# A forget-gate chain in two parts, an order of work per engine, and a layer norm's high parts first

**Profile.** The page is one execution under the profiler, slowest core; times in us unless marked ns, Lnnn a source line. Parts: engine busy times, 40 slices in busy tenths (PEclk is TensorE's granted clock), DMA queues, the critical chain, the costliest instruction groups (busy, mean ns, idle before and its releaser), DMA issues.

```text
span 1365.1 us, 19610 instructions
## 1 busy us (share of the span) xinstructions
PE 1311.1 (96%) x7423; PEld 1136.7 (83%) x7423; DVE 955.5 (70%) x1272; ACT 728.8 (53%) x995; POOL 154.2 (11%) x137
## 2 busy tenths in 40 slices
PE   8999999699999999999999999999998999999996
PEld 6888887587888888888898888888887987888884
DVE  6666676869766677666667677666669678787777
ACT  6444456765444455444567665444545453556662
POOL 2200002258200000000024410000004110000000
PEclk9999999799999999999999999999999999999998
DMA  8655543055666546555544256555623353455650
GB/s 282 219 189 194 199 147 131 34 148 172 216 195 196 187 155 214 186 185 190 179 155 155 93 187 211 194 193 184 185 93 94 96 180 124 147 192 193 206 184 31
DMA packets 165425, 229.24 MB, mean 168 GB/s; under 512 B 4027, under 2 KB 135354, under 8 KB 165248
## 3 DMA queue, kind: packets, MB, share of 16 engines
q1 hardware_dynamic: 163120, 221.33, 49.6%
q0 software_dynamic: 2160, 7.24, 1.8%
q10 hardware_dynamic: 96, 0.02, 0.0%
HBM read 227.52 MB, written 1.05 MB: 167 GB/s over the span
## 4 chain that ended last, share of the span: by engine, by line
PE 83%; DVE 10%; ACT 3%; issue 3%; POOL 1%; DMA 0%; SPq 0%; DVEq 0%; ACTq 0%
PE ps L428 28%; PE ps L435 15%; PE ps L374 12%; PE ps L375 11%; PE ps L376 11%; DVE w_lo L304 3%; POOL p_sb L1445 1%; PE ps L1358 1%; PE ps L658 1%; ACT w_hi L296 1%; PE ps L2181 1%; DVE h_both L694 0%; PE ps L1321 0%; PE ps L526 0%; ACT h_both L677 0%
## 5 line engine op out<-in xcount | busy, mean ns | idle before, releaser
L304 DVE TENSOR_TENSOR w_lo<-raw,w_hi 128x2048 fp32r<-128x2048 f32 x208 | 484.6, 2331 | 111.0 <-ACT w_hi L296 110.8
L428 PE MATMUL ps<-h_both,w_hi 128*128 128x512 f32 x1760 | 423.0, 392 | 4.4 <-DVE h_both L694 1.5
L296 ACT ACTIVATE w_hi<-raw 128x2048 fp32r<-128x2048 f32 x208 | 396.2, 1906 | 16.9 <-PE ps L376 15.4
L428 PEld LDWEIGHTS ps<-h_both,w_hi 128*128 128x128 f32 x1760 | 325.8, 188 | 70.9 <-DVE s_sb L883 2.1
L435 PEld LDWEIGHTS ps<-h_both,w_lo 128*128 128x128 f32 x1760 | 227.0, 191 | 9.5 <-DVE w_lo L327 0.3
L435 PE MATMUL ps<-h_both,w_lo 128*128 128x256 f32 x1760 | 230.8, 283 | 0.0
L877 ACT ACTIVATE s_sb<-ps 128x512 f32<-128x512 f32 x88 | 52.5, 596 | 231.3 <-PE ps L435 231.3
L374 PE MATMUL ps<-w_hi,gu_hi 128*128 128x512 f32 x400 | 156.6, 392 | 0.5 <-DVE w_lo L304 0.5
L375 PE MATMUL ps<-w_hi,gu_lo 128*128 128x512 f32 x400 | 156.4, 391 | 0.0
L376 PE MATMUL ps<-w_lo,gu_hi 128*128 128x512 f32 x400 | 155.9, 390 | 0.0
L883 DVE TENSOR_TENSOR s_sb<-ps,s_sb 128x512 f32<-128x512 f32 x88 | 60.7, 690 | 103.1 <-ACT s_sb L877 103.1
(11 more groups left out here) (337 smaller groups left out, 1672.9 us busy)
## 6 DMA issues: line engine op xcount, KB each, us to landing
raw<-in_ffn_w_up_dram SPq DMA_DIRECT2D x44, 1024.0 KB, 5.3
raw<-in_ffn_w_down_dram SPq DMA_DIRECT2D x44, 1024.0 KB, 4.8
raw<-in_ffn_w_gate_dram SPq DMA_DIRECT2D x43, 1024.0 KB, 5.3
raw<-in_w_up_dram SPq DMA_DIRECT2D x22, 1024.0 KB, 5.1
raw<-in_w_in_dram SPq DMA_DIRECT2D x14, 1024.0 KB, 5.3
raw<-in_odd_w_qkv_dram SPq DMA_DIRECT2D x12, 1024.0 KB, 5.1
raw<-in_w_down_dram SPq DMA_DIRECT2D x11, 1024.0 KB, 4.9
raw<-in_even_w_in_dram SPq DMA_DIRECT2D x4, 1024.0 KB, 5.2
```

The costliest lines, as they stand in the source:

```text
L296: act.activation(w_hi[slot][:, :], raw[slot][:, :], ACT.Copy).then_inc(w_hi_ready, 1)
L304: dve.tensor_tensor(w_lo[slot][:, :], raw[slot][:, :], w_hi[slot][:, :].bitcast(F32), ALU.subtract).then_inc(w_lo_ready, 1)
L428: pe.matmul(PS[:, bank, :], a[:, k, t * P:(t + 1) * P], h_both[:, :, k, :], start=k == 0, stop=False, skip_group_check=True)
```

**Old kernel.**

| | us |
|---|---|
| median of 3 runs | 1368.01 (1366.67 to 1370.88) |
| the profiled execution, its own time | 1366.93 |
| its span in the trace | 1365.1 |

**Task.**

```python
def odd_mixer(h, w_qkv, rel_bias, w_out, rows):          # 16 heads of 64
    q, k, v = jnp.split(h @ w_qkv, 3, axis=-1)
    ...
    return neighbourhood_attention(q, k, v, rel_bias, rows) @ w_out

x = _layer_norm(x, ln_emb_g, ln_emb_b)
proj = x @ w_in[l]
q_a, k_a, v_a, f_a, q_r, f_r, i_r, g_r = jnp.split(proj, SPLIT_POINTS, axis=-1)
logf_a = jax.nn.log_sigmoid((f_a + fox_f_bias[l])).transpose(0, 2, 1)
# _fox_attention: c = cumsum(logf); s = q k^T + c_i - c_j; causal; softmax; p v
o_a = _fox_attention(heads(q_a), heads(k_a), heads(v_a), logf_a)
...
# the recurrence: k_r from f_r, q through silu, scores with products of gates
o_r = _hgrn2_chunked(heads(silu(q_r)), heads(k_r), heads(i_r), heads(logf_r))
...
mix = jnp.concatenate([o_a, o_r], axis=-1) @ w_o[l]
x = _layer_norm(DEEPNORM_ALPHA * x + mix, ln_mix_g[l], ln_mix_b[l])
h = _causal_depthwise_conv(x @ w_up[l], conv_w[l], conv_b[l])
a, u = jnp.split(h, 2, axis=-1)
ffn = (jax.nn.gelu(a, approximate=False) * u) @ w_down[l]
```

**Modification.** First, the first units behind the two layer norms (`wide_unit_halves`, `feat_unit_halves`) take all products with `h_hi` of a half as soon as ScalarE has written it (`ready_hi`), and those with `h_lo` behind them; the transposes of the third and fourth quarter stand behind the low products. In the last network the 512-column product with both parts becomes two of 256 columns. Its norm turns into banks 4 to 7, and 4 filler products stand where 7 did. Second, the last three instructions of the forget-gate chain become a step of their own (`fox_decay`), three `split_lo` and several reads later on VectorE. And TensorE, ScalarE, VectorE and GpSimd each have an own list in the odd mixer. The arithmetic stays the same. In the `REC` list only the line with the new step is shown.

```diff
@@ -483,12 +483,22 @@
 
             slot = n % RING
             pe.wait_ge(w_lo_ready, n + 1)
+            a, b = feat_view(w_hi[slot]), feat_view(w_lo[slot])
             for half in range(2):
-                norm.ready(pe, 4 * half)
+                norm.ready_hi(pe, half)
                 ks = range(4 * half, 4 * half + 4)
                 for t in range(2):
-                    wide_hi(pe, slot, t, t, ks)
-                    last = wide_lo(pe, slot, t, t, ks)
+                    f = slice(t * P, (t + 1) * P)
+                    for k in ks:
+                        pe.matmul(PS[:, t, 0:S], a[:, k, f], h_hi[:, k, :], start=k == 0, stop=False, skip_group_check=True)
+                        pe.matmul(PS[:, t, 0:S], b[:, k, f], h_hi[:, k, :], start=False, stop=k == KC - 1,
+                                  skip_group_check=True)
+                norm.ready(pe, 4 * half)
+                for t in range(2):
+                    f = slice(t * P, (t + 1) * P)
+                    for k in ks:
+                        last = pe.matmul(PS[:, t, S:2 * S], a[:, k, f], h_lo[:, k, :], start=False, stop=k == KC - 1,
+                                         skip_group_check=True)
                     if half == 0:
                         norm.pe_turn(pe, 2 + t)
             last.then_inc(w_released, 1)
@@ -500,13 +510,18 @@
             pe.wait_ge(w_lo_ready, n + 1)
             a, b = feat_view(w_hi[slot]), feat_view(w_lo[slot])
             for half in range(2):
+                norm.ready_hi(pe, half)
+                for t in range(2):
+                    f = slice(t * P, (t + 1) * P)
+                    o = PS[:, bank, t * S:(t + 1) * S]
+                    for k in range(4 * half, 4 * half + 4):
+                        pe.matmul(o, a[:, k, f], h_hi[:, k, :], start=(t, k) == (0, 0), stop=False, skip_group_check=True)
+                        pe.matmul(o, b[:, k, f], h_hi[:, k, :], start=False, stop=False, skip_group_check=True)
                 norm.ready(pe, 4 * half)
                 for t in range(2):
                     f = slice(t * P, (t + 1) * P)
+                    o = PS[:, bank, t * S:(t + 1) * S]
                     for k in range(4 * half, 4 * half + 4):
-                        o = PS[:, bank, t * S:(t + 1) * S]
-                        pe.matmul(o, a[:, k, f], h_hi[:, k, :], start=(t, k) == (0, 0), stop=False, skip_group_check=True)
-                        pe.matmul(o, b[:, k, f], h_hi[:, k, :], start=False, stop=False, skip_group_check=True)
                         last = pe.matmul(o, a[:, k, f], h_lo[:, k, :], start=False, stop=k == KC - 1,
                                          skip_group_check=True)
                     if half == 0:
@@ -768,6 +783,10 @@
                         kk = 4 * half + k
                         m = pe.transpose(PS[:, self.banks[q], k * P:(k + 1) * P], self.src[:, tb, kk * P:(kk + 1) * P], ident)
                     m.then_inc(self.turned, 1)
+
+            def ready_hi(self, pe, half):
+
+                pe.wait_ge(self.hi, self.at * 4 + 2 * half + 2)
 
             def ready(self, pe, k):
 
@@ -1981,6 +2000,8 @@
                 dlink(dve, dve.tensor_tensor(f_m, f_m, f_a, ALU.subtract))
                 dlink(dve, dve.tensor_tensor_scan(f_c, ones, f_m, 0.0, ALU.mult, ALU.add))
 
+            def dve_decay(self, dve):
+
                 dve.tensor_scalar(fox_query, f_c, fox_col[2], fox_col[3], ALU.mult, ALU.add)
                 dlink(dve, dve.tensor_scalar(f_m, f_c, fox_col[0], fox_col[1], ALU.mult, ALU.add))
                 dve.tensor_tensor(fox_key, f_m.unsqueeze(1).to_broadcast([P, 4, S]),
@@ -2288,7 +2309,7 @@
         n_ffn1_1 = LateNorm(3, first_unit["ffn1_1"] + 1, 8, wides=3, **ffn_after_ffn)
         n_mix_1 = LateNorm(4, first_unit["odd_in"] + 1, 24, wides=4, **after_ffn)
         n_ffn2_1 = LateNorm(5, first_unit["ffn2_1"] + 1, 40, wides=5, **after_out)
-        n_emb, n_conv = Norm(0, first_unit["rec_in"] + 1, X), Norm(2, first_unit["conv_ffn"] + 1, X)
+        n_emb, n_conv = Norm(0, first_unit["rec_in"] + 1, X), Norm(2, first_unit["conv_ffn"] + 1, X, (4, 5, 6, 7))
         n_gated = Norm(1, None, XN, (2, 3, 2, 3))
         final_x = sem("final_x")
         mixed_x = sem("mixed_x")
@@ -2428,30 +2449,40 @@
 
         EVEN_GPSIMD = steps("banded_q1-0 v-0 axial-1 exp1-8 exp1-10 exp1-12 exp1-14")
 
-        ODD = steps("split_hi-2 split_lo-2 unit-0 split_hi-3 split_lo-3 unit-1 split_hi-4 split_lo-4 unit-2 "
-                    "scores-0 max-0 split_hi-5 exp-0 split_lo-5 unit-3 split_hi-6 split_lo-6 unit-4 turn-0 split_hi-7 hi-0 lo-0 split_lo-7 unit-5 "
-                    "scores-1 max-1 split_hi-8 exp-1 split_lo-8 unit-6 values-0 out_hi-0 turn-1 "
-                    "scores-2 out_lo-0 max-2 hi-1 split_hi-9 lo-1 exp-2 split_lo-9 unit-7 values-1 out_hi-1 turn-2 "
-                    "scores-3 out_lo-1 max-3 hi-2 split_hi-10 lo-2 exp-3 split_lo-10 unit-8 values-2 out_hi-2 turn-3 "
-                    "scores-4 out_lo-2 max-4 hi-3 split_hi-11 lo-3 exp-4 split_lo-11 unit-9 values-3 out_hi-3 turn-4 "
-                    "scores-5 out_lo-3 max-5 hi-4 split_hi-12 lo-4 exp-5 split_lo-12 unit-10 split_hi-13 split_lo-13 unit-11 values-4 out_hi-4 turn-5 "
-                    "scores-6 out_lo-4 max-6 hi-5 lo-5 exp-6 first-0 values-5 out_hi-5 turn-6 "
-                    "scores-7 out_lo-5 max-7 hi-6 lo-6 exp-7 out-0 values-6 out_hi-6 turn-7 hi-7 out_lo-6 lo-7 "
-                    "out-1 values-7 out_hi-7 out_lo-7 out-2 out-3")
+        ODD_TENSOR = steps("unit-0 unit-1 unit-2 scores-0 unit-3 unit-4 turn-0 scores-1 unit-5 unit-6 values-0 scores-2 "
+                           "turn-1 unit-7 values-1 scores-3 turn-2 unit-8 scores-4 values-2 turn-3 unit-9 scores-5 values-3 "
+                           "turn-4 unit-10 unit-11 values-4 turn-5 scores-6 first-0 scores-7 values-5 turn-6 out-0 values-6 "
+                           "turn-7 out-1 values-7 out-2 out-3")
+
+        ODD_SCALAR = steps("split_hi-2 unit-0 split_hi-3 unit-1 split_hi-4 split_hi-5 unit-2 exp-0 unit-3 split_hi-6 "
+                           "split_hi-7 hi-0 unit-5 exp-1 split_hi-8 hi-1 split_hi-9 exp-2 unit-6 unit-7 out_hi-0 hi-2 exp-3 "
+                           "split_hi-10 out_hi-1 hi-3 exp-4 unit-9 out_hi-2 split_hi-11 split_hi-12 hi-4 split_hi-13 unit-10 "
+                           "out_hi-3 exp-5 unit-11 hi-5 out_hi-4 exp-6 out_hi-5 hi-6 exp-7 out_hi-6 out-0 hi-7 out-1 "
+                           "out_hi-7 out-2 out-3")
+
+        ODD_VECTOR = steps("split_lo-2 unit-0 unit-1 split_lo-3 max-0 unit-2 split_lo-4 split_lo-5 exp-0 unit-3 split_lo-6 "
+                           "max-1 unit-5 exp-1 lo-0 split_lo-7 max-2 lo-1 split_lo-8 unit-6 exp-2 split_lo-9 unit-7 out_lo-0 "
+                           "max-3 lo-2 exp-3 max-4 split_lo-10 exp-4 lo-3 out_lo-1 unit-9 out_lo-2 split_lo-11 lo-4 max-5 "
+                           "unit-10 split_lo-12 out_lo-3 exp-5 unit-11 split_lo-13 lo-5 max-6 exp-6 out_lo-4 max-7 out_lo-5 "
+                           "lo-6 exp-7 out_lo-6 lo-7 out-0 out_lo-7 out-1 out-2 out-3")
+
+        ODD_GPSIMD = steps("unit-0 unit-1 unit-2 exp-0 unit-3 exp-1 exp-2 unit-6 unit-7 exp-3 exp-4 unit-10 exp-5 unit-11 "
+                           "exp-6 exp-7")
 
         ODD_NEEDS = {("scores", 0): 2, ("scores", 2): 4, ("values", 0): 5, ("scores", 4): 7, ("values", 4): 8, ("scores", 6): 10}
...
-                    "level-0 split_hi-7 split_lo-7 second-5 level_mm-0 level-1 level_read-0 first-6 scores-0 max-0 exp-0 "
...
+                    "mm128-0 read128-0 level-0 split_hi-7 split_lo-7 fox_decay-0 second-5 level_mm-0 level-1 "
...
@@ -2565,7 +2596,7 @@
                 else:
                     m.then_inc(bias_masked, 1)
             fox.pool_load(pool)
-            for what, n in ODD:
+            for what, n in ODD_GPSIMD:
                 if what == "unit":
                     odd_in.pool(pool, n)
                 else:
@@ -2633,7 +2664,7 @@
             n_ffn1_1.act(act)
             ffn1_1.act(act)
             n_mix_1.act(act)
-            for what, n in ODD:
+            for what, n in ODD_SCALAR:
                 if what == "unit":
                     odd_in.act(act, n, split=False)
                 elif what == "split_hi":
@@ -2724,7 +2755,7 @@
             n_ffn1_1.dve(dve)
             ffn1_1.dve(dve, following=n_mix_1)
             n_mix_1.dve(dve)
-            for what, n in ODD:
+            for what, n in ODD_VECTOR:
                 if what == "unit":
                     odd_in.dve(dve, n, split=False)
                 elif what == "split_lo":
@@ -2745,6 +2776,8 @@
                     split_lo(dve, rec_in.u0 + n)
                 elif what == "fox_chain":
                     fox.dve_chain(dve)
+                elif what == "fox_decay":
+                    fox.dve_decay(dve)
                 elif what == "gates":
                     rec.dve_gates(dve)
                 elif what == "diag_read":
@@ -2823,7 +2856,7 @@
```

(16 more changed lines are left out.)

**Predicted.** TensorE, busy 96% of the span, was taken to bound the kernel. 1368.0 less 1.9 (norms), 1.0 (forget gates) and 1.2 (odd mixer) gave 1363.9 us; keeping a little less, the forecast was 1364.2 us, range 1360.3 to 1368.0 us.

**Effect.** Change in run time: -0.27%.

The kernel after took 1364.26 us (median of 20 runs, 1360.44 to 1369.42) against 1367.58 us before (20 runs). The ratio is 0.9973, with an interval of 0.9962 to 0.9984: 3.7 us less by the ratio, 3.3 us by the medians.

A forecast was written before the change was run, and what follows sets the result against it.

The forecast's parts named there:

- the norms: First units behind two layer norms: starting at the high parts and three fewer fillers save 1.9 us in all.
- the forget gates: Third block's mixer: moving the decay back takes some 3 us off TensorE's wait for the silu; 1.0 us kept.
- the odd mixer: Odd mixer: engines with orders of their own start exps and splits sooner, 1.2 us gained; at most 2.9 us possible.
- The step that failed: Forget gates: 3.8 us of moved VectorE work gives TensorE a new wait at the first scores, leaving 1.0 us.
- the later stages are bound by TensorE: Stages behind the changed places: TensorE bounds them, so what it wins stays won.
- The failed step: Odd mixer: separate engine orders start exps and splits sooner, taking half of the named 2.4 us, 1.2 us.
- the named waits: Odd mixer: 2.4 us of TensorE's 2.9 us idle, mostly for GpSimd's scaled probabilities and the turned outputs.
- The other side that the prediction named: Odd mixer's fixed orders add some 3 us of wait behind a late exp, decay's gain lost: 1369.5 us; slower 0.08.

**Why the prediction came out right, and which of its terms did not.**

Predicted were 1364.2 us, from 1.9 us for the norms, 1.0 us for the forget gates and 1.2 us for the odd mixer. Measured were 1364.26 us against 1367.58 us, ratio 0.9973 (0.9962 to 0.9984). That the total came out within 0.1 us is luck: two terms were wrong and cancelled. The forget gates gave 2.4 us by the trace and not 1.0 us, and the odd mixer's lists made their stage 0.7 us longer and not 1.2 us shorter.

**The main cause is the moved decay.** With the last three instructions of the forget-gate chain put behind the seventh split and nothing else changed, the kernel took 1365.75 us beside 1368.23 us, ratio 0.998 (0.9965 to 0.9995). TensorE's wait for ScalarE's silu, which stood behind those instructions, fell from 3.39 to 0.78 us, and by the trace 2.4 us stayed won at the end of the mixer. In the kernel with the whole change the stretch from the third block's norm, first quarter turned, to the products behind the silu is 3.9 us shorter than before (38.40 against 42.27 us): 2.6 us of it are this wait, and 1.25 us are the norm's. The step that failed was that VectorE would give most of the gain back, as TensorE would find a new wait at the first scores. With this part alone the pause there grew by 0.1 us (0.49 against 0.35 us), and with the whole change it was as before (0.37 us). In the trace of the kernel after, the moved instructions, the read of the unit and the product behind it ran like this on VectorE, beside one instruction of GpSimd, and TensorE came to the bias of the first scores after all of them:

```profile
1049.27 2.63 POOL L2064 TENSOR_TENSOR qk_feat<-arena 128x1024 f32<-128x1024 f32 x1 [2.47 <-ACT arena L2180]
...
1050.07 1.98 DVE L2005 TENSOR_SCALAR xn_tok<-p_sb,consts 128x256 f32<-128x256 f32 x1
1051.97 0.40 DVE L2006 TENSOR_SCALAR p_sb<-p_sb,consts 128x256 f32<-128x256 f32 x1
1052.41 1.22 DVE L2007 TENSOR_TENSOR t_feat<-p_sb,consts 128x1024 f32<-128x1024 f32 x1
1053.55 0.68 DVE L1251 TENSOR_TENSOR fox_k_lo<-ps,qk_hi 128x512 fp32r<-128x512 f32 x1
1054.15 0.68 DVE L2189 TENSOR_TENSOR arena<-arena 128x512 f32<-128x512 f32 x1
...
1055.96 0.93 PE L2016 MATMUL ps<-t_feat,xn_tok 40*128 40x128 f32 x8
```

In the kernel before, the same instruction of GpSimd and the product behind VectorE's read of the unit were

```profile
1055.21 2.63 POOL L2043 TENSOR_TENSOR qk_feat<-arena 128x1024 f32<-128x1024 f32 x1 [2.47 <-ACT arena L2159]
...
1056.62 1.78 DVE L2168 TENSOR_TENSOR arena<-arena 128x512 f32<-128x512 f32 x1
```

The three moved instructions cost 3.6 us in their new place and 3.8 us before, so hardly anything was saved on them. But GpSimd's instruction, beside which the product had taken 1.78 us before and 0.68 us here, now ran beside the first of them, and VectorE's read was over 1.7 us before TensorE came. TensorE was late because 6.8 us of half clock lay ahead, behind its 2.08 us wait for the first level; at the whole clock it would have come some 3.4 us earlier and waited about 1.7 us for the read that ended at 1054.2 us (an estimate from these rows). So most of the wait that I priced is hidden behind the clock and not absent: the way I had described was there, and what I had not seen is that TensorE would come late too.

**The norms were priced well in sum.** I had, at each of the two, 0.7 us for skipping VectorE's low parts and 0.4 us for the fillers, less 0.3 us in the last network: 1.9 us. With this part alone, the trace shows 1.25 us at the third block's norm and 0.5 us at the last one; the times (ratio 0.9991, 0.9971 to 1.001) can't tell it from nothing. TensorE's wait is 0.69 instead of 1.41 us at both. In the last network TensorE then waits 0.5 us for VectorE's split of the first down unit, which came only 0.5 us earlier than before, counted from the norm; there was no such wait before. That the later stages are bound by TensorE was wrong for this one place.

**The odd mixer's term failed, and in its own stage it had the wrong sign.** I took 1.2 us of gain. With the four lists alone the kernel took 1368.56 us beside 1368.23 us, ratio 1.0007 (0.9989 to 1.0026), and the stage itself was 0.7 us longer, 118.67 against 117.98 us. It took 118.66 or 118.67 us in all three traces with these lists and 117.95 to 117.98 us in all four with the one list. The failed step is that orders of their own would start work sooner and so take half of the named waits away. They also placed VectorE's split of a weight unit beside GpSimd's subtraction, which took 2.57 instead of 1.27 us. This subtraction makes the low part of a projection unit, for which the scores wait; I had read its row as a wait for the turned outputs. TensorE's wait for it grew to 2.05 us (0.70 us before), and 3.4 us at half clock followed. With that split one step later, GpSimd took 1.27 us, the wait was 0.71 us, no spell followed, and the stage took 116.62 us, 1.4 us less than with the one list. So a gain of the size that I forecast was in the orders, and the place of one split took it away. The other side that the prediction named, a fixed order that makes TensorE wait some 3 us more in the odd mixer and a moved decay that gives its gain back, came in part: a fixed order did make TensorE wait, but through two engines side by side and not through a late exp, by 1.35 us and a spell, and the decay kept its gain.

The page "Advanced Engine Details and Errata" of the Trainium skill, section "GPSIMD Details", says that GpSimd shares a read and a write interface with VectorE and conflicts with VectorE's instructions of two SBUF inputs. The traces agree: the split has two such inputs, and beside it the subtraction took 2.57 us instead of 1.27 us.

**A term was missing: where the clock falls.** I had treated the clock as given. Over the runs of all kernels 0.001 of mean clock goes with 0.96 us. Corrected to one mean clock at that rate (all figures so corrected are estimates), the kernel after is 4.5 us faster than before (mean of 30 runs 1364.56 us at 0.9860, mean of 58 runs 1367.96 us at 0.9871). The lists of the odd mixer alone are then 1.6 us faster (1368.41 us at 0.9850): what they won in work they paid in clock. With the one split later they are 1.5 us faster, now at a clock of 0.9878. The same sum gives 2.8 us for the moved decay and 1.8 us for the norms; the three add up to more than the whole by 1.7 us, about twice the uncertainty of such a sum (each part 0.4 to 0.5 us), so they may not be independent; that stays open.

Eight traces order the spells. Each cell has the length of TensorE's wait and of the half clock behind it, in us:

| kernel | wait for GpSimd, odd mixer | wait for the silu | wait for the first level | near 1100 and 1130 us |
|---|---|---|---|---|
| before | 0.70, none | 3.39, 3.4 | 2.04, none | none |
| moved decay alone | 0.71, none | 0.78, none | 2.09, 3.4 | none |
| norms alone | 0.71, none | 3.38, 10.2 | 0.94, none | 3.4 and 3.4 |
| products in the silu's wait | 0.71, none | 0.18, none | 2.08, 6.8 | none |
| odd mixer's lists alone | 2.05, 3.4 | 3.39, 3.4 | 2.06, none | none |
| the lists, one split later | 0.71, none | 3.40, 6.8 | 1.00, none | 3.4 and 3.4 |
| after | 2.02, 3.4 | 0.77, none | 2.08, 6.8 | 3.4 and 3.4 |
| after, second trace | 2.02, 3.4 | 0.77, none | 2.08, 6.8 | none |

The spells start between 0.8 us before and 1.8 us after the end of the wait. The wait of 2.1 us for the first level had one behind it only where none had followed the silu, so without the long wait the half clock moved and did not go away, and filling the silu's wait with products won nothing (ratio 0.9999, 0.9986 to 1.0012). The waits near 1100 and 1130 us (1.04, 0.8 and 0.61 us) are the same in all eight traces, and three of them have the two spells.

The page "TensorE: Matmul & The Clock Gate" of the Trainium skill, section "Part 1: The HAM clock gate", has two states, of 1.2 and 2.4 GHz, set by how busy the array has been, and its section "HAM oscillation" prices slow time at half its length. The traces agree: 512-column products start every 0.43 us in a spell and every 0.23 us outside, and 3.3 us of half clock ahead of the first level made that stretch 1.6 us longer (14.08 against 12.51 us).

**What to carry to other kernels.**

Ask of a moved instruction which wait it stood in front of, and of its new place which engine it runs beside: 3.8 us of VectorE work cost TensorE 2.6 us in one place and 0.1 us in another, where half clock had made TensorE late as well, while a split beside a GpSimd instruction turned an order that looked better into one with a 2 us wait. Check a wait of TensorE that grows to 2 us for the half clock behind it, since that can cost as much as the wait. And when a change is worth a few tenths of a per cent, compare stages between marks and runs at their mean clock; the ends of two single traces differed by 0.1 us here, where the medians differ by 3.3 us.

**What the runs showed of the hardware that I had not expected.**

In the two mixers, waits of 2.0 us, not only the one of 3.4 us, had spells of half clock behind them, in seven cases of nine. The two without, of 2.04 and 2.06 us, ended 11 us after another spell. A spell taken away at one wait came back behind the next, up to twice as long (6.8 instead of 3.4 us). What decides whether the spells near 1100 and 1130 us come is open: the waits in front of them were alike in all eight traces.

Beside work of GpSimd, instructions of VectorE took longer, and unevenly so: a 128x256 instruction with one input and scalars took 1.98 us instead of 0.41 us, a 128x512 product 1.78 us instead of 0.68 us, a split of 128x2048 3.08 us instead of 2.28 us.
